# Plain f32 matmuls in place of three split products in a two-layer transformer trunk, with the weights stationary in the up and the q/k projections

### Which function is being tuned?

```python
D_MODEL, SEQ, DEPTH, D_FF, N_EXPERTS, TOP_K = 1024, 256, 2, 2816, 8, 2
def swiglu(h, w1, w3, w2):
    return (jax.nn.silu(h @ w1) * (h @ w3)) @ w2
def moe_ffn(h, w_router, w1, w3, w2):
    ...
    for e in range(N_EXPERTS):
        y = y + gates[..., e:e + 1].astype(h.dtype) * swiglu(h, w1[e], w3[e], w2[e])
    return y
def reference(...):
    cond = jax.nn.silu(c)
    for l in range(DEPTH):
        mod = cond @ w_ada[l] + b_ada[l]
        sh_a, sc_a, gt_a, sh_f, sc_f, gt_f = jnp.split(mod[:, None, :], ADA_CHUNKS, axis=-1)
        h = rms_norm(x, g_attn[l]) * (1.0 + sc_a) + sh_a
        x = x + (1.0 + gt_a) * token_mixer(h, positions, l, w_in[l], ...)
        h = rms_norm(x, g_ffn[l]) * (1.0 + sc_f) + sh_f
        y = swiglu(...) if l % 2 == 0 else moe_ffn(...)
        x = x + (1.0 + gt_f) * y
    return rms_norm(x, g_final)
```

### What was edited?

Unit splitting, its tiles and its semaphores are gone: matmuls read the raw f32 unit, one plain f32 matmul for each product. In the up projections (and for the differential q and k, `run_heads`) the weights are now the stationary operand, 128 x 128 at a time, and the activations move: 128 columns in an expert pass, 256 in layer 0. The results come out transposed, so that the transposes of the activation and of q and k are gone. An up unit now holds all 1024 rows of 128 columns of w1 and of w3, so that each unit is worked by 16 matmuls and gives its own silu and product. The down projection, the other projections, the gather and the scatter keep their operands' places. The layout that the host gives the up weights changes with it. Layer 0 combines an adaLN group one block later.

```diff
-        def act_hi(eng, u):
-
-            eng.wait_ge(raw_loaded[u.slot], u.loaded)
-            for part, (cs, hs) in enumerate(u.parts):
-                wait(eng, unit_done, u.hi_free[part])
-                nc.scalar.activation(w_hi[:, u.hi_slot, hs], raw[:, u.slot, cs], ACT.Copy).then_inc(hi_ready, 1)
-
-        def dve_lo(eng, u):
-
-            for part, (cs, hs) in enumerate(u.parts):
-                eng.wait_ge(hi_ready, u.ready[part])
-                nc.vector.tensor_tensor(w_lo[:, u.slot, cs], raw[:, u.slot, cs],
-                                        w_hi[:, u.hi_slot, hs].bitcast(F32), ALU.subtract).then_inc(lo_ready, 1)
...
-            def evac_split(fill, scale, shift):
-
-                f, s = fill_of[fill], sfill_of[fill]
+            def evac_to_tx(fill, chunk, scale, shift):
+
+                f = fill_of[fill]
                 act.wait_ge(filled, f + 1)
-                wait(act, split_t, 2 * (s - 1))
                 for i in range(len(scale)):
-                    ins = nc.scalar.activation(h32[:, s % 2, i * SEQ:(i + 1) * SEQ], bank[4 + f % 3][:, i * SEQ:(i + 1) * SEQ],
+                    ins = nc.scalar.activation(TX[:, chunk + i, :], bank[4 + f % 3][:, i * SEQ:(i + 1) * SEQ],
                                                ACT.Identity, bias=shift[i] if shift else 0.0, scale=scale[i])
                 ins.then_inc(evacuated, 1)
...
-            def silu_part(j, tiles, up, base_s):
+            def silu_part(u, up, width, b, base):
 
                 act.wait_ge(unit_done, up.done)
-                wait(act, act_done, base_s + tiles * j)
-                for t in range(tiles):
-                    b = bank[4 + t] if tiles == 2 else bank[2 + j % 2]
-                    nc.scalar.activation(silu[:, t, :], b[:, 0:FB], ACT.Silu).then_inc(silu_done, 1)
-
-            def aT_hi_part(j, tiles, base_h):
-                act.wait_ge(aT_filled, base_h + (j + 1))
-                b = bank[6 if tiles == 2 else 4]
-                w = 2 * P * tiles
-                nc.scalar.activation(aT[tiles][0][:, j % 2, 0:w], b[:, 0:w], ACT.Copy).then_inc(aT_hi_ready, 1)
+                wait(act, act_done, base + u - 1)
+                nc.scalar.activation(silu[:, u % 2, 0:width], b[:, 0:width], ACT.Silu).then_inc(silu_done, 1)
...
-            def act_part(j, tiles, base_s):
-                for t in range(tiles):
-                    dve.wait_ge(silu_done, base_s + (tiles * j + t + 1))
-                    if t == 0:
-
-                        wait(dve, aT_filled, (base_s if isinstance(base_s, int) else base_s - BLOCKS) + j)
-                    b = bank[4 + t] if tiles == 2 else bank[2 + j % 2]
-                    nc.vector.tensor_tensor(act_f[:, t, :], b[:, FB:2 * FB], silu[:, t, :], ALU.mult).then_inc(act_done, 1)
-
-            def aT_lo_part(j, tiles, base_h):
-                dve.wait_ge(aT_hi_ready, base_h + (j + 1))
-                b = bank[6 if tiles == 2 else 4]
-                w = 2 * P * tiles
-                nc.vector.tensor_tensor(aT[tiles][1][:, j % 2, 0:w], b[:, 0:w], aT[tiles][0][:, j % 2, 0:w].bitcast(F32), ALU.subtract).then_inc(aT_lo_ready, 1)
+            def act_part(u, width, b, base):
+                dve.wait_ge(silu_done, base + u + 1)
+                nc.vector.tensor_tensor(aT[:, u % 4, 0:width], b[:, width:2 * width], silu[:, u % 2, 0:width], ALU.mult).then_inc(act_done, 1)
...
-            def products(dst, first, last, hi, lo, u, cs):
-
-                wh, wl = w_hi[:, u.hi_slot, u.hi_cols(cs)], w_lo[:, u.slot, cs]
-                nc.tensor.matmul(dst, hi, wh, start=first, stop=False)
-                nc.tensor.matmul(dst, hi, wl, start=False, stop=False)
-                return nc.tensor.matmul(dst, lo, wh, start=False, stop=last)
...
                     cks = chunks_of[i]
+                    pe.wait_ge(raw_loaded[u.slot], u.loaded)
                     for k, c in enumerate(cks):
-                        if k in (0, 2):
-                            pe.wait_ge(lo_ready, u.ready[k // 2])
                         if kind:
                             wait_chunk(kind, group[1], c)
                         for t in range(TILES):
-                            hi, lo = chunk(c, t)
-                            ins = products(bank[2 * (q % 2) + t][:, 0:width], i == 0 and k == 0, i == len(units) - 1 and k == len(cks) - 1,
-                                           hi, lo, u, slice(k * width, (k + 1) * width))
-                        if k in (1, len(cks) - 1):
-                            ins.then_inc(unit_done, 1)
+                            ins = nc.tensor.matmul(bank[2 * (q % 2) + t][:, 0:width], TX[:, c, t * P:(t + 1) * P],
+                                                   raw[:, u.slot, k * width:(k + 1) * width],
+                                                   start=(i == 0 and k == 0), stop=(i == len(units) - 1 and k == len(cks) - 1))
+                    ins.then_inc(unit_done, 1)
+
+            def run_heads(group, units):
+
+                q = acc_of[group]
+                pe.wait_ge(*acc_free[q - 2])
+                for i, u in enumerate(units):
+                    pe.wait_ge(raw_loaded[u.slot], u.loaded)
+                    for k in range(4):
+                        for h in range(4):
+                            ins = nc.tensor.matmul(bank[2 * (q % 2) + h // 2][:, (h % 2) * SEQ:(h % 2 + 1) * SEQ],
+                                                   raw[:, u.slot, k * NB + h * P:k * NB + (h + 1) * P], TX[:, 4 * i + k, :],
+                                                   start=(i == 0 and k == 0 and h % 2 == 0), stop=(i == 1 and k == 3 and h % 2 == 1))
+                    ins.then_inc(unit_done, 1)
...
-                for gi, (_, _, w) in enumerate(IN_GROUPS):
-                    run_group(("in", l, gi), [Unit(("in", l, gi, kh)) for kh in range(2)], [range(4), range(4, 8)], w,
-                              None if gi else "h")
+                for gi, (name, _, w) in enumerate(IN_GROUPS):
+                    units = [Unit(("in", l, gi, kh)) for kh in range(2)]
+                    if name in ("dq", "dk"):
+                        run_heads(("in", l, gi), units)
+                    else:
...
-                for qk, src in ((0, dq), (1, dk)):
-                    for hp in range(2):
-                        fill(("dT", l, qk, hp), [(src[:, t, (2 * hp + hh) * P:(2 * hp + hh + 1) * P], P) for hh in range(2) for t in range(TILES)])
...
-            def up_half(j, kh, tiles, u, stationary, base_s):
-
-                if kh == 0:
-
-                    wait(pe, act_done, base_s + (2 * j if tiles == 2 else j - 1))
-                for k in range(4):
-                    if k in (0, 2):
-                        pe.wait_ge(lo_ready, u.ready[k // 2])
-                    if j == 0 and tiles == 2:
-                        wait_chunk("f", 0, 4 * kh + k)
-                    for t in range(tiles):
-                        hi, lo = stationary(4 * kh + k, t)
-                        b = bank[4 + t] if tiles == 2 else bank[2 + j % 2]
-                        ins = products(b, kh == 0 and k == 0, kh == 1 and k == 3, hi, lo, u, slice(k * NB, (k + 1) * NB))
-                    if k in (1, 3):
-                        ins.then_inc(unit_done, 1)
-
-            def transpose_act(j, tiles, base_s, base_h):
-                pe.wait_ge(act_done, base_s + tiles * (j + 1))
-                wait(pe, aT_lo_ready, base_h + j)
-                b = bank[6 if tiles == 2 else 4]
+            def up(u, w, moving, width, b, free):
+
+                wait(pe, act_done, free)
+                pe.wait_ge(raw_loaded[w.slot], w.loaded)
+                for k in range(KC):
+                    if u == 0 and width == SEQ:
+                        wait_chunk("f", 0, k)
+                    for i in range(2):
+                        ins = nc.tensor.matmul(b[:, i * width:(i + 1) * width], raw[:, w.slot, (2 * k + i) * P:(2 * k + i + 1) * P],
+                                               moving[:, k, :], start=(k == 0 and i == 0), stop=(k == KC - 1 and i == 1))
+                ins.then_inc(unit_done, 1)
+
+            def down(j, tiles, w, base):
+
+                pe.wait_ge(act_done, base + 2 * j + 2)
+                pe.wait_ge(raw_loaded[w.slot], w.loaded)
                 for c in range(2):
                     for t in range(tiles):
-                        i = c * tiles + t
-                        ins = nc.tensor.transpose(b[:, i * P:(i + 1) * P], act_f[:, t, c * P:(c + 1) * P], ident)
-                ins.then_inc(aT_filled, 1)
-
-            def down(j, tiles, u, base_h, then=None):
-
-                pe.wait_ge(aT_lo_ready, base_h + (j + 1))
-                for c in range(2):
-                    pe.wait_ge(lo_ready, u.ready[c])
-                    for t in range(tiles):
-                        i = c * tiles + t
-                        hi, lo = aT[tiles][0][:, j % 2, i * P:(i + 1) * P], aT[tiles][1][:, j % 2, i * P:(i + 1) * P]
                         for half in range(2):
```

(143 more changed lines are left out.)

270 lines of the change are left out of this document (55 added, 215 removed).

### What does the profiler show before the change?

One profiled execution on the slowest core, in us unless ns is written; L12 is line 12 of the kernel. 1 busy time (PEld: TensorE's weight loads), 2 busy tenths in 40 slices (PEclk: granted clock), 3 DMA queues, 4 the chain that ended last, 5 costly groups with the idle time before them and its releaser, 6 DMA issues.

```text
span 1516.8 us, 20536 instructions
## 1 busy us (share of the span) xinstructions
PE 1378.9 (91%) x6684; PEld 1085.2 (72%) x6684; DVE 1123.9 (74%) x1570; ACT 898.5 (59%) x1373; POOL 18.3 (1%) x29
## 2 busy tenths in 40 slices
PE   3887887999999798769999999999999999999995
PEld 1766556777776776657778878878778788777884
DVE  6896655344443534667989899899898998998987
ACT  2443444343333545655777777777777777777774
POOL 0010000000000000000000000000000000000000
PEclk9998878999999899888999999999999999999998
DMA  9744633666665444035989899899888998898980
GB/s 360 296 168 144 245 139 111 250 237 248 263 238 182 143 166 181 1 111 205 355 331 349 337 354 344 340 345 359 329 345 338 356 348 337 340 362 331 349 315 28
DMA packets 57053, 401.16 MB, mean 264 GB/s; under 512 B 6448, under 2 KB 6832, under 8 KB 9776
## 3 DMA queue, kind: packets, MB, share of 16 engines
q1 hardware_dynamic: 56720, 399.52, 70.1%
q10 hardware_dynamic: 288, 1.05, 0.2%
HBM read 399.49 MB, written 1.05 MB: 264 GB/s over the span
## 4 chain that ended last, share of the span: by engine, by line
PE 73%; DVE 5%; issue 3%; ACT 2%; DVEq 0%; POOL 0%; ACTq 0%; POOLq 0%
PE bank L1239 22%; PE bank L1240 21%; PE bank L1241 21%; PE bank L1527 2%; PE bank L1449 1%; PE bank L1255 1%; DVE w_lo L423 1%; PE bank L1275 1%; ACT w_hi L417 1%; PE bank L1267 1%; PE bank L1324 1%; PE bank L1539 1%; PE bank L1540 1%; ACT ada_p L560 0%; PE bank L1353 0%
## 5 line engine op out<-in xcount | busy, mean ns | idle before, releaser
L423 DVE TENSOR_TENSOR w_lo<-raw,w_hi 128x1024 fp32r<-128x1024 f32 (+2 forms) x666 | 769.2, 1206 | 116.8 <-ACT w_hi L417 116.8
L417 ACT ACTIVATE w_hi<-raw 128x1024 fp32r<-128x1024 f32 (+2 forms) x666 | 652.8, 1041 | 78.1 <-PE bank L1241 77.1
L1239 PE MATMUL bank<-w_hi,xg_hi 128*128 128x512 f32 x704 | 287.1, 408 | 3.8 <-DVE xg_lo L1180 3.8
L1240 PE MATMUL bank<-w_lo,xg_hi 128*128 128x512 f32 x704 | 279.3, 397 | 0.0
L1241 PE MATMUL bank<-w_hi,xg_lo 128*128 128x512 f32 x704 | 279.3, 397 | 0.0
L1239 PE MATMUL bank<-w_hi,TH 128*128 128x512 f32 (+2 forms) x440 | 172.9, 393 | 6.7 <-DVE w_lo L423 4.7
L1240 PE MATMUL bank<-w_lo,TH 128*128 128x512 f32 (+2 forms) x440 | 169.2, 384 | 0.0
L1241 PE MATMUL bank<-w_hi,TL 128*128 128x512 f32 (+2 forms) x440 | 168.9, 384 | 0.0
L1241 PEld LDWEIGHTS bank<-w_hi,xg_lo 128*128 128x128 f32 x704 | 132.9, 189 | 32.0
L1239 PEld LDWEIGHTS bank<-w_hi,xg_hi 128*128 128x128 f32 x704 | 133.0, 189 | 31.8 <-issue 3.9
L1240 PEld LDWEIGHTS bank<-w_lo,xg_hi 128*128 128x128 f32 x704 | 133.3, 189 | 28.1
(11 more groups left out here) (232 smaller groups left out, 1323.2 us busy)
## 6 DMA issues: line engine op xcount, KB each, us to landing
raw<-in_w_moe SPq DMA_DIRECT2D x266, 1024.0 KB, 4.8
raw<-in_w_static SPq DMA_DIRECT2D x103, 1024.0 KB, 4.9
raw<-in_w_static SPq DMA_DIRECT2D x8, 576.0 KB, 3.9
raw<-in_w_static SPq DMA_DIRECT2D x4, 768.0 KB, 17.2
x<-in_x SPq DMA_DIRECT2D x1, 1024.0 KB, 8.3
out<-xn SPq DMA_DIRECT2D x2, 512.0 KB, 2.7
gate_a<-in_b_ada ACTq DMA_DIRECT2D x1, 512.0 KB, 8.7
gate_f<-in_b_ada ACTq DMA_DIRECT2D x1, 512.0 KB, 12.0
```

The costliest lines, as they stand in the source:

```text
L417: nc.scalar.activation(w_hi[:, u.hi_slot, hs], raw[:, u.slot, cs], ACT.Copy).then_inc(hi_ready, 1)
L423: nc.vector.tensor_tensor(w_lo[:, u.slot, cs], raw[:, u.slot, cs], w_hi[:, u.hi_slot, hs].bitcast(F32), ALU.subtract).then_inc(lo_ready, 1)
L1239: nc.tensor.matmul(dst, hi, wh, start=first, stop=False)
L1240: nc.tensor.matmul(dst, hi, wl, start=False, stop=False)
```

### How long did it take before?

| | before |
|---|---|
| median of three runs | 1515.7 us (1515.33 to 1516.96) |
| span of the profiled execution | 1516.8 us |
| TensorE matmul (PE) busy | 1378.9 us (91%), 6684 instructions |
| TensorE weight load (PEld) busy | 1085.2 us (72%) |
| VectorE (DVE) busy | 1123.9 us (74%) |
| ScalarE (ACT) busy | 898.5 us (59%) |
| read from HBM | 399.49 MB, 264 GB/s over the span |
| unit loads of expert weights | 266 of 1 MB |

### What was expected?

The prediction took TensorE to bound the expert passes: 1516 us plus 280 (eight passes), 60 (layer 0's network) and 20 (attention) gave 1876 us, set at 1865 for possible slack in the plain rows, range 1770 to 1925 us.

### Faster or slower?

The kernel now needs 14.4% more time.

The kernel after takes 1735.7 us (1732.4 to 1736.6, four runs) against 1516.0 us before: a ratio of 1.1443, 95% interval 1.1426 to 1.1459. It is 220 us slower. The profiled execution has a span of 1729.8 us, 213 us more than that of before.

A forecast was written before the change was run, and what follows sets the result against it.

The forecast's parts named there:

- TensorE sets the expert pass, so freeing the other engines gains nothing there.: Expert pass: TensorE busy 99.56 of 100 us, so taking splitting off ScalarE and VectorE is off the path.
- A plain f32 product is dearer than three split ones.: TensorE matmuls: a plain f32 product of 512 columns takes 0.96 us, three split products about 0.70 us.
- What it costs: Expert units: 0.25 us a matmul makes an up unit 4.0 us; a down unit takes 3.6 to 3.8 us.
- Layer 0's network +60 us.: Layer 0's network: up 7.8 and down 7.4 us against 5.6 a unit, about +65 us less 5 of transposes.
- Attention +20 us net.: Attention projections: some 25 us longer a layer, less about 30 us together for split waits and q/k transposes.
- The way to the other side: Expert passes: plain passes at 0.23 us per 512 columns, pass load-bound at about 91 us, kernel about 1400 us; faster 0.06.
- The three terms: Additions to 1516 us: about 280 for eight expert passes, 60 for layer 0's network, 20 for attention.

### Why the kernel became slower, and why the forecast of its size missed

**The main cause.** A plain f32 product costs TensorE more than the three fp32r products that it replaces, and TensorE is what an expert pass waits for. With 512 columns moving, one plain product takes 0.86 us (two records 0.43 us apart) and three split ones 0.70 us (three of 0.233 us). With this replacement alone, operands, splitting and transposes left as they were, the kernel took 1763.9 us against 1516.1, and an expert pass 120.5 us against 100.45. The Trainium skill, FP8 and Floating Point Precision, section TensorE Precision Notes, says that true FP32 takes four passes through the array; the traces show two records of 0.43 us for a product, and one split product of the same 512 columns every 0.233 us, a ratio of 3.7. That is near four if one split matmul is taken as one pass, which no run here tests.

**Where the freed work went.** The change took 830 us off VectorE and 674 us off ScalarE. In the expert passes this was worth nothing: TensorE was busy 99.6 of 100 us before and 100% after. Outside the passes the kernel after is some 58 us shorter than the kernel with plain products in the old places (29 us before layer 0's network, 15 in it, 11 in layer 1, 3 at the end): no splitting, no transposes, the up and the q/k projections turned. Inside the passes it is 3.1 us longer each, 25 us in all. The net is the 33 us between the two profiled executions (1762.6 and 1729.8 us); the medians, 1763.9 and 1735.7, are 28 us apart. How the 58 us divide between splits, transposes, orientation and clock was not measured: before layer 0's network the granted clock was 0.89 in the one execution and 0.94 in the other. (The same instructions of the kernel after took 254.1 us up to there at 0.94, and 256.2 us at 0.91 in another execution.)

**Did the turn hurt?** Hardly: an up unit of 32 records at 0.1116 us takes 3.57 us, and in the old places 3.43 us. But what sets these 0.1116 us is not the moving columns alone. With 64 instead of 128 columns moving the spacing stayed at 0.111 us; with 64 stationary columns as well it fell to 0.061 us. At 128 by 128 the load of the block takes as long as its columns do (a quarter of the 0.43 us of 512 columns is 0.108 us), so the new place of the weights is at the very edge. It costs almost nothing with plain f32. With split products it was expensive: with the operands of the expert up products exchanged in the kernel before, an up unit went from 2.8 to 5.3 us by its spacing. That makes 1960 us; the kernel took 2146.5, and the rest goes with a standstill of some 3 us and a granted clock of 0.50 for about 44 us in each pass.

**The forecast, step by step.**

- *TensorE sets the expert pass, so freeing the other engines gains nothing there.* Right: 100% busy after, and the pass followed TensorE's own sum, 123.6 us. When half of the stationary and half of the moving columns of the expert up matmuls were left out, the pass fell to 89.5 us with the DMA share at 0.98, so the loads had been no bound.
- *A plain f32 product is dearer than three split ones.* Right, shown by the replacement alone.
- *What it costs: 0.25 us with 128 columns and 0.96 us with 512, taken as 0.9 to 0.96.* This is the term that was mis-sized, and the step that failed. Measured in long runs: 0.223 and 0.86 us. I had divided the stretch from a group's start to the next group's start by the number of its matmuls. Each stretch held about 0.1 us that occurs once, at an edge. The eight records of 128 columns (208.63 to 209.62) were followed by matmuls on a block of 32 columns: the last record starts at 209.41, and the next group 0.21 us later instead of 0.11. The two records of 512 columns (204.23 to 205.19) followed 1.16 us in which TensorE stood idle: the second started 0.53 us after the first instead of 0.43, and the next group 0.43 us after that, as these views of the two stretches show:

```profile
209.41 0.28 PE L1353 MATMUL bank<-dv,pT 128*128 128x128 f32 x1
209.62 0.64 PE L1255 MATMUL bank<-raw,cond_rep 128*32 128x512 f32 x4
...
204.23 0.70 PE L1264 MATMUL bank<-ada_p,consts 128*128 128x512 f32 x1 [1.16 <-ACT ada_p L560]
...
204.76 0.59 PE L1264 MATMUL bank<-ada_p,consts 128*128 128x512 f32 x1
205.19 0.27 PE L1337 MATMUL bank<-consts,probs 128*128 128x128 f32 x1
```

  In a group of four matmuls or of one, that made the cadence 10 to 12% too long. The trace of before also holds eight such records of 128 columns followed by a like matmul:

```profile
600.92 1.06 PE L1353 MATMUL bank<-dv,pT 128*128 128x128 f32 x8
601.82 0.28 PE L1324 MATMUL bank<-mT 96*128 96x128 f32 x1
```

  Here they take 0.90 us, 0.112 us a record, as in the kernel after. I had seen that the rows might hold slack, but took off only 11 us for it (1876 to 1865). With 3.57 and 3.44 us for the units the same sum gives 123.6 us for a pass instead of 135, and +185 us instead of +280 for the eight.
- *Layer 0's network +60 us.* Same term in the main: up 7.0 and down 6.87 us a unit instead of 7.8 and 7.4. (With 5.6 us a unit before, my own terms make +68 us ahead of the transposes, not the +65 that I wrote.) The measured units make +45, less 5 for the transposes; measured +28 us. The other 12 us were not traced; the granted clock was 0.97 in this stage before and 1.00 after.
- *Attention +20 us net.* Measured 6 us less before layer 0's network and 9 us more in layer 1, +3 in all. The products were oversized here too. The granted clock ahead of layer 0's network was 0.89 before and 0.94 after, so a part of the 6 us is clock; what the missing waits and transposes gave was not separated from it.
- *The way to the other side: plain passes at the split products' rate, and an expert pass bound by its loads.* It did not come. With 0.43 us for a record of 512 columns against 0.233, plain f32 runs at about half of that rate.
- *The range.* The three terms were too large by 95 us (expert passes), 32 us (layer 0's network) and 17 us (attention), 144 us in all. The lower end, 1770 us, lay 106 us under the sum of 1876, so it took in three quarters of that, and the time fell 34 us below it.

### What carries over to other kernels?

Before three fp32r products are replaced by one plain f32 product, compare what TensorE takes for them, here 0.70 against 0.86 us for 512 columns: the splitting that goes away is a gain only where VectorE or ScalarE is waited for. Read a matmul's cadence from the starts inside a run of alike ones, and keep the start after an idle stretch and the hand-over to another kind as terms of their own (here about 0.1 us each), else a short group overstates the cadence. If weights are made the stationary operand, compare the load of a block (here 0.11 us for 128 f32 columns) with the time of the columns that move on it; with 64 moving f32 columns on a block of 128 the load was what was paid.

### What did the runs show that was not expected?

- 64 moving columns cost as much as 128 with a stationary block of 128 f32 columns: two gathers stood 123.60 us apart with 64 and 123.61 us with 128.
- An fp32r matmul of 128 columns on a new block has the same spacing, 0.11 us, as a plain f32 pass, though at 512 columns it is 0.23 against 0.43 us. In the trace of before, the bf16 gather's 48 matmuls of 128 by 128 took 2.67 us up to the next group, 0.056 us each, half of it.
- With the expert up products split and turned, the granted clock of TensorE, 1.00 in the passes of all other kernels but for the start of the first pass in some, was 0.50 for 41 to 48 us in each pass. Each time TensorE had stood still for 2.8 to 4.1 us just before or as the clock fell, in seven of the eight with nothing in the profile that it waited for. Inside the passes of the other kernels there is no such standstill. What made it stand still is open: this kernel has 33208 instructions against 20536 and its instruction queue moved 1.92 MB against 0.44, but no run tests whether that is the cause.
- How fast the loads from HBM run did not change the cadence. With half of the stationary and moving columns left out they ran at 388 GB/s, and a down unit took 3.53 us instead of 3.44; but the starts inside it lie 0.429 us apart as in the kernel after, and the rest is its first spacing, 0.53 us behind a group with blocks of 64 columns:

```profile
1011.11 0.70 PE L1215 MATMUL bank<-raw,aT 128*128 128x512 f32 x1
...
1011.64 1.02 PE L1215 MATMUL bank<-raw,aT 128*128 128x512 f32 x2
```
